# Block one of a two-block transformer: 22 of 32 gate strips moved out of the mixers into a stage of seven-product pairs behind the input norm

## The diff under test

gate_tiles(...) of the four mixers now covers 10 gate strips in place of 32 (2, 2, 2 and 4, in place of 12, 5, 6 and 9), the tables of filler chunks and the leads are shorter to match, and first_group makes the other 22 strips as 11 pairs by GateSevens, ahead of its last half strip. The operand combinations of x are made by a new class FirstForms, on GpSimd, VectorE and ScalarE while the rwkv strips are made. A pair is 7 products of 12 matmuls of 128x512. Left out below: the reuse of semaphores under new names (Signals.renew) and the buffers' addresses.

```diff
+class FirstForms:
+    MADE, SPLIT = ("t1", "t3", "t2", "t4"), ("t2", "t3", "t4")
+    READ = {"t1": 4, "t3": 3, "t2": 5, "t4": 5}
+    def __init__(self, core, sig, x_in, low, his):
+        self.c, self.sig, self.x_in, self.his = core, sig, x_in, his
+        self.raw, self.los = ({n: x[:, k:k + 4, half(h)] for n, (k, h) in zip(self.MADE, GateForms.QUARTERS)} for x in (x_in, low))
+    x = GateForms.x
+    def whole(self, eng, h, k, end):
+        eng.wait_ge(self.sig["x_lo"], KT * h + end)
+        return eng.tensor_tensor(self.x_in[:, k:end, half(h)], self.c.xh[:, k:end, half(h)].bitcast(F32),
+                                 self.c.xl[:, k:end, half(h)].bitcast(F32), ALU.add)
+    def whole_pool(self, pool, h, k):
+        self.whole(pool, h, k, k + 2).then_inc(self.sig["x_whole"], 1)
+    def sum(self, dve, i):
+        x11, x12, x22, x21 = (self.raw[n] for n in self.MADE)
+        if i == 0:
+            self.whole(dve, 1, KT // 2, KT).then_inc(self.sig["gate_t"], 1)
+            return
+        out, x, y = ((x11, x12, x11), (x12, x22, x12), (x22, x22, x11), (x21, x21, x22))[i - 1]
+        dve.wait_ge(self.sig["x_whole"], self.sig.at("x_whole", 6))
+        dve.wait_ge(self.sig["gate_t"], self.sig.at("gate_t", i))
+        dve.tensor_tensor(out, x, y, ALU.subtract).then_inc(self.sig["gate_t"], 1)
+    def hi(self, act, name):
+        act.wait_ge(self.sig["gate_t"], self.sig.at("gate_t", self.MADE.index(name) + 2))
+        act.activation(self.his[name], self.raw[name], ACT.Copy).then_inc(self.sig["gate_t_hi"], 1)
+    def low(self, eng, name, k, end):
+        eng.wait_ge(self.sig["gate_t_hi"], self.sig.at("gate_t_hi", self.MADE.index(name) + 1))
+        eng.wait_ge(self.sig["gate_t"], self.sig.at("gate_t", self.READ[name]))
+        return eng.tensor_tensor(self.los[name][:, k:end, :], self.raw[name][:, k:end, :],
+                                 self.his[name][:, k:end, :].bitcast(F32), ALU.subtract)
+    def lo(self, dve, name):
+        self.low(dve, name, 0, 4).then_inc(self.sig["gate_t_lo"], 1)
+    def lo_pool(self, pool, k):
+        self.low(pool, "t1", k, k + 2).then_inc(self.sig["gate_t1_lo"], 1)
+    def ready(self, pe, name):
+        if name == "t1":
+            pe.wait_ge(self.sig["gate_t1_lo"], self.sig.at("gate_t1_lo", 2))
+        else:
+            pe.wait_ge(self.sig["gate_t_lo"], self.sig.at("gate_t_lo", self.SPLIT.index(name) + 1))
...
-            self.st.freed_held(pe, self.number(p, n) // 2, hold=1)
+            self.st.freed_held(pe, self.number(p, n) // 2, hold=self.hold)
...
+        def gates_by_sevens(n):
+            flat_place = lambda buf, i: [flat(buf[:, st.place(i)])[:, 512 * b:512 * b + 512] for b in range(2)]
+            slots = [*(more_raw[:, i, :] for i in range(4)), *flat_place(core.wr, n - 1)]
+            places = [(more_w[:, 0, :], more_w[:, 1, :]), *zip(flat_place(core.wh, n - 2), flat_place(core.wl, n - 2)),
+                      *zip(flat_place(core.wh, n - 1), flat_place(core.wl, n - 1))]
+            feed = Feed(sig, slots, places, w_sums, Freed(st, sig, n, own=4))
+            forms = FirstForms(core, sig, raw, low, t_his)
+            def quarter(k0, h):
+                return (lambda k: core.xh[:, k0 + k, half(h)]), (lambda k: core.xl[:, k0 + k, half(h)])
+            x = {"b11": quarter(0, 0), "b21": quarter(4, 0), "b22": quarter(4, 1), **{t: forms.x(t) for t in FirstForms.MADE}}
+            sevens = GateSevens(core, st, sig, feed, forms, x, sum(p is not None for p in st.places), 0)
+            for i in range(gate_tiles[0], gate_tiles[1], 2):
+                sevens.plan(a["w_in"], GATE0 + i * P, gates, (i - KT) * P)
+            feed.elsewhere.update(range(1, sevens.count))
+            st.feeds.append(feed)
+            return feed, sevens, forms
...
+        HELD = 2 * KT - 1
+        for n, (h, j) in enumerate(strips):
+            if n == HELD:
+                st.hold()
+                feed, sevens, forms = gates_by_sevens(st.held)
             i = st.strip(col_strip(a["w_in"], RWKV0 + j * P, 0))
             tiles[h, j] = (st.tile(i), i)
...
+            st.load(sp, 6)
+            feed.fetch(sp, 3)
+            st.load_held(sp)
+            feed.fetch(sp, len(feed.loads) - 1)
             st.load(sp, len(st.strips))
...
-            for h, j in strips:
+            for n, (h, j) in enumerate(strips):
                 t, i = tiles[h, j]
+                if n == HELD:
+                    for p in range(sevens.count):
+                        sevens.tensor(pe, p)
+                if n >= HELD:
+                    sevens.left(pe, n - HELD)
...
-            mixes(2 * KT - 8)
+            mixes(1)
+            forms.hi(act, "t1")
+            feed.hi(act, 0)
+            mixes(1)
+            forms.hi(act, "t3")
+            mixes(1)
+            forms.hi(act, "t2")
+            mixes(2)
+            forms.hi(act, "t4")
+            mixes(1)
+            for u in (1, 2):
+                feed.hi(act, u)
+            mixes(1)
+            for u in (3, 4):
+                feed.hi(act, u)
+            def resume(act, n):
+                if n in (4, 6):
+                    at = st.held + (n - 4) // 2
+                    st.hi(act, st.ends[at - 2], at + 1, True)
+            for p in range(sevens.count):
+                sevens.scalar(act, p, (lambda n: resume(act, n)) if p == sevens.count - 1 else None)
+            sevens.store(act, sevens.count - 1, "c12")
+            mixes(1)
+            sevens.all_stored(act)
...
-            shifts(2 * KT - 8)
+            forms.sum(dve, 0)
+            for i in range(1, 5):
+                forms.sum(dve, i)
+                shifts(1)
+            for name in FirstForms.SPLIT:
+                forms.lo(dve, name)
+                shifts(1)
+            for p in range(sevens.count):
+                sevens.vector(dve, p)
+            shifts(1)
...
-            for h, j in strips:
+            for n, (h, j) in enumerate(strips):
+                if n == HELD:
+                    for u in (3, 4):
+                        feed.lo(pool, u)
+                    for p in range(sevens.count):
+                        sevens.gpsimd(pool, p)
+                    for i in range(2):
+                        at = st.held + i
+                        st.lo(pool, st.ends[at - 2], at + 1, True)
                 st.lo(pool, tiles[h, j][0])
+                if 2 <= n < 8:
+                    forms.whole_pool(pool, *((0, 0), (0, 2), (0, 4), (0, 6), (1, 0), (1, 2))[n - 2])
+                if n == KT:
+                    feed.lo(pool, 0)
+                if n in (KT + 3, KT + 4):
+                    forms.lo_pool(pool, 2 * (n - KT - 3))
+                if n == KT + 5:
+                    for u in (1, 2):
+                        feed.lo(pool, u)
...
-    slot = first_group(nc, core, a, k, z, col_strip(w, HGRN0, 0), col_strip(w, HGRN0 + 512, 0))
+    slot = first_group(nc, core, a, k, z, gates, (10, 32), col_strip(w, HGRN0, 0), col_strip(w, HGRN0 + 512, 0))
...
-        gate_tiles(fill, range(12))
+        gate_tiles(fill, range(4, 6))
...
-        gate_tiles(fill, range(12, 17))
+        gate_tiles(fill, range(6, 8))
...
-        gate_tiles(fill, range(17, 23))
+        gate_tiles(fill, range(8, 10))
...
-        gate_tiles(fill, range(23, 32))
+        gate_tiles(fill, range(4))
...
-                            dict(norm=3, tr1=8, tr2=1, J2=1, J4=1, J8t=1, X4=1, X8=2, TW16=1, Y16=1, TW32=2, Y32=1, TW64=2,
-                                 Y64=1, TA=2, TAt=1, PP=1, c0=2, c1=1, c2=1, c3=1, U=1, y=1, bg=1),
-                            for_hgrn, (col(GLA0 + 512),), (col(GLA0),), [(zt[:, n, :], rows(z_hgrn, n)) for n in (2, 0, 4)], 15)
+                            dict(norm=1, tr1=3, tr2=1, J2=1, J4=1, J8t=1, X4=1, TW16=1, Y16=1, TW32=1, Y32=1, TW64=2,
+                                 Y64=1, TA=1, c0=1, bg=1),
+                            for_hgrn, (col(GLA0 + 512),), (col(GLA0),), [(zt[:, n, :], rows(z_hgrn, n)) for n in (2, 0, 4)], 10)
...
-                              lambda n: dict(var=1, l0=12 if n == 0 else 5, l1=1, l2=1, l3=1, l4=1, l5=1, l6=1, l7=1, kt=3,
-                                             psi=2, y=3 if n == 0 else 2) | (dict(l0=3, kt=4, psi=3) if n == 2 else {}),
+                              lambda n: dict(var=1, l0=5 if n == 0 else 2, l1=1, l2=1, l3=1, l4=1, l5=1, l6=1, l7=1, kt=2,
+                                             psi=2, y=3 if n == 0 else 1),
...
-                              lambda n: dict(var=1, l0=9 if n == 0 else 5, l1=1, l2=1, l3=1, l4=1,
-                                             l5=1, l6=1, l7=1, kt=2 if n == 0 else 3, psi=2, y=3)
-                              | (dict(l0=3, kt=4, psi=3) if n == 1 else {}),
-                              for_ret, (col(GATE0 + 23 * P),), (col(GATE0 + 24 * P),),
+                              lambda n: dict(var=1, l0=3 if n == 0 else 2, l1=1, l2=1, l3=1, l4=1,
+                                             l5=1, l6=1, l7=1, kt=2, psi=1, y=1),
```

(74 more changed lines are left out.)

## What the kernel has to compute

```python
x = layer_norm(x, ln_in_w, ln_in_b)
z = x @ w_in[i]                         # 1024 x (ret, rwkv, gla, hgrn columns + 4 * 1024 gate columns)
z_ret, z_rwkv, z_gla, z_hgrn, z_gate = split_cols(z, GROUP_COLS)
branches = (retnet_branch(z_ret), rwkv7_branch(z_rwkv, ...), gla_branch(z_gla, ...), hgrn2_branch(z_hgrn, ...))
merged = jnp.zeros_like(x)
for n in range(N_BRANCH):
    gate = jax.nn.sigmoid(z_gate[..., n * D_MODEL:(n + 1) * D_MODEL])
    merged = merged + gate * (branches[n] @ w_branch[i, n])
x = layer_norm(ALPHA * x + merged @ w_mix_out[i], ln_mix_w[i], ln_mix_b[i])
# then a convolutional FFN, and a second block with attention, pooling and an MLP
```

## Baseline

| what | before |
|---|---|
| time, median of 3 runs | 3287.34 us (3284.38 to 3288.77) |
| the profiled execution, its time | 3288.68 us |
| the profiled execution, its span | 3286.5 us |
| granted TensorE clock, mean | 0.997 |
| TensorE (PE) busy | 3244.4 us, 99% |
| VectorE (DVE) busy | 1872.9 us, 57% |
| ScalarE (ACT) busy | 1347.6 us, 41% |
| GpSimd (POOL) busy | 1352.3 us, 41% |
| L291, the filler's matmuls | 3 x 832, first at 120.8 us, last at 997.2 us |

### Profiler output for the unedited kernel

One profiled execution on the slowest core, in us unless ns is written; L12 is line 12 of the kernel. 1 busy time (PEld: TensorE's weight loads), 2 busy tenths in 40 slices (PEclk: granted clock), 3 DMA queues, 4 the chain that ended last, 5 costly groups with the idle time before them and its releaser, 6 DMA issues.

```text
span 3286.5 us, 48647 instructions
## 1 busy us (share of the span) xinstructions
PE 3244.4 (99%) x19042; PEld 2622.2 (80%) x19042; DVE 1872.9 (57%) x2504; ACT 1347.6 (41%) x2153; POOL 1352.3 (41%) x850
## 2 busy tenths in 40 slices
PE   9999999999999999999999999999999999999998
PEld 7877787777778878888788878888886888888886
DVE  6333425646446779777783446434663266555678
ACT  5333324343224464333443355224423353445444
POOL 4312124545322846544525654541112665454102
PEclk9999999999999999999999999999999999999999
DMA  4221213232537323333563344332343332345664
GB/s 129 75 65 59 69 56 114 79 100 72 147 93 247 114 80 101 97 106 100 200 200 100 94 120 123 103 117 87 114 133 108 121 96 80 120 157 196 217 194 148
DMA packets 413346, 388.83 MB, mean 118 GB/s; under 512 B 23584, under 2 KB 329632, under 8 KB 410304
## 3 DMA queue, kind: packets, MB, share of 16 engines
q1 hardware_dynamic: 386208, 341.68, 33.8%
q10 hardware_dynamic: 26912, 44.05, 3.9%
HBM read 295.58 MB, written 90.08 MB: 117 GB/s over the span
## 4 chain that ended last, share of the span: by engine, by line
PE 45%; DVE 3%; ACT 1%; issue 1%; POOL 0%; DMA 0%; DVEq 0%; ACTq 0%
PE psum L2152 18%; PE psum L5169 9%; PE psum L2792 8%; PE psum L3404 5%; PE psum L1737 2%; PE psum L1780 1%; PE psum L2828 1%; DVE ffn_form_lo L5158 0%; PE psum L1767 0%; DVE conv L3167 0%; DVE acc L5205 0%; ACT w_hi L2084 0%; PE psum L1755 0%; PE psum L1757 0%; DVE w_lo L2686 0%
## 5 line engine op out<-in xcount | busy, mean ns | idle before, releaser
L2103 POOL TENSOR_TENSOR w_lo<-w_raw,w_hi 128x1024 fp32r<-128x1024 f32 (+1 forms) x226 | 548.1, 2425 | 964.0 <-ACT w_hi L2084 962.0
L2084 ACT ACTIVATE w_hi<-w_raw 128x1024 fp32r<-128x1024 f32 (+1 forms) x227 | 234.6, 1034 | 396.2 <-PE psum L2152 338.9
L291 PE MATMUL psum<-x_hi,w_hi 128*128 128x512 f32 x832 | 355.0, 427 | 3.1 <-ACT gate L335 3.0
L291 PE MATMUL psum<-x_hi,w_lo 128*128 128x512 f32 x832 | 326.9, 393 | 0.0
L291 PE MATMUL psum<-x_lo,w_hi 128*128 128x512 f32 x832 | 326.4, 392 | 0.0
L2152 PE MATMUL psum<-x_hi,w_hi 128*128 128x512 f32 x816 | 312.6, 396 | 3.7 <-DVE w_lo L2112 1.9
L2152 PE MATMUL psum<-x_lo,w_hi 128*128 128x512 f32 x816 | 308.0, 390 | 0.0
L2152 PE MATMUL psum<-x_hi,w_lo 128*128 128x512 f32 x816 | 307.9, 390 | 0.0
L2686 POOL TENSOR_TENSOR w_lo<-w_raw,w_hi 128x512 fp32r<-128x512 f32 x117 | 159.0, 1360 | 127.5 <-ACT w_hi L2659 117.3
L291 PEld LDWEIGHTS psum<-x_hi,w_hi 128*128 128x128 f32 x832 | 156.8, 188 | 48.8 <-issue 14.9
L2152 PEld LDWEIGHTS psum<-x_hi,w_hi 128*128 128x128 f32 x816 | 153.2, 188 | 39.9 <-issue 5.1
(11 more groups left out here) (849 smaller groups left out, 7997.2 us busy)
## 6 DMA issues: line engine op xcount, KB each, us to landing
w_raw<-in_w_in SPq DMA_DIRECT2D x99, 512.0 KB, 4.5
merge_raw<-gates ACTq DMA_DIRECT2D x48, 512.0 KB, 4.7
x_raw<-mlp_forms SPq DMA_DIRECT2D x76, 256.0 KB, 3.4
gates<-gate SPq DMA_DIRECT2D x32, 512.0 KB, 3.0
w_raw<-in_w_mlp_out SPq DMA_DIRECT2D x54, 256.0 KB, 3.3
mlp_forms<-mlp_staged SPq DMA_DIRECT2D x13, 1024.0 KB, 3.9
w_raw<-in_w_ffn_up SPq DMA_DIRECT2D x24, 512.0 KB, 3.9
ffn_x_raw<-ffn_forms SPq DMA_DIRECT2D x46, 256.0 KB, 3.7
```

What stands on the lines that cost most here:

```text
L291: last = pe.matmul(bank, w[:, k, :], x[:, k, half(h)], start=(k == 0 and j == 0), stop=(k == KT - 1 and j == 2))
L2084: act.activation(self.view(self.c.wh, i), self.view(self.c.wr, i), ACT.Copy).then_inc(self.sig["w_hi"], 1)
L2103: pool.tensor_tensor(self.view(self.c.wl, i), self.view(self.c.wr, i), self.view(self.c.wh, i).bitcast(F32), ALU.subtract).then_inc(self.s ...
```

## Expected

The prediction took TensorE to bound the kernel: 3287 us, less 38 for matmuls, plus 44 in rwkv, 12 in the linear mixers and 3 at the dense stage, gave 3308 us, between 3270 and 3335 us.

## On the chip

Slower: a run takes 4.2% more time than it did.

| what | before | after |
|---|---|---|
| time, median | 3287.45 us (3284.38 to 3288.77, 4 runs) | 3425.24 us (3421.84 to 3433.15, 4 runs) |
| ratio, 95% interval | 1 | 1.0424 (1.0402 to 1.0446): 138 us slower |
| the profiled execution, its time and span | 3288.68 us, 3286.5 us | 3433.15 us, 3431.4 us |
| granted TensorE clock, mean | 0.997 | 0.979 |

The first lines of the page of the changed kernel: each engine's busy time, then TensorE's busy share in 40 slices.

What follows compares the result with a forecast made beforehand.

Steps and rivals of the forecast that it cites:

- A dense matmul costs 0.226 us, the 11 pairs 209 us, and the strips taken out 239 us.: Matmul cost on TensorE: 22 strips leave the mixers and 11 pairs of 84 matmuls are added, 38 us gained with the late-burst estimate.
- the further 8 us put down to filler bursts that start late: In the mixers, an estimated saving of another 8 us, since filler bursts between small matmuls start late.
- The rwkv mixer exposes 44 us, 11 us in each of its four units.: In the rwkv mixer, steps that lose filler leave TensorE waiting some 11 us a unit, 44 us in four units.
- tr1 3.8 us a unit and norm 1.9: In each rwkv unit, five chunks taken from tr1 and two from norm, against 3.5 us of slack, expose 5 us.
- the state steps: In each rwkv unit, these have 0.9 us of slack and lose a 1.36 us chunk three times, exposing 1.4 us.
- X8, TAt, PP and y: In each rwkv unit, these steps lose their only cover and expose about 1.1 us each, estimated from evictions.
- "I allow 12 us for all three" linear mixers.: In hgrn, gla and ret, 12 us exposed in all, judged from the slack of hgrn's kt operand.
- The clock was put at nothing.: For the whole kernel, the prediction had no term for a change of TensorE's granted clock.
- 3 us for the dense stage's surroundings.: At the dense stage, 3 us lost where splits, stores and buffers meet.
- The way to the other side that the prediction named: Chains start earlier, exposing 20 us instead of 59, kernel 3269 us; chance of faster by over 0.2% 0.31.

## Afterwards

### Why the prediction was wrong

The forecast was 3308 us: slower, by 21 us. It is slower, by 138 us. The filler is the gate-strip and z-strip matmuls put ahead of the steps of the four mixers (rwkv and the three linear ones hgrn, gla and ret), to keep TensorE at work while it would wait for results. The main cause is that the mixers gave back only 89 us of the 239 us of filler matmuls taken out of them (92 us in a kernel that had only this half of the change and left the 22 strips uncomputed), while the dense stage that makes the same strips costs 209 us of matmuls and 20 us around them (231.5 us in a kernel that had only this stage). The filler had been running in the shadow of the mixers' serial chains. The seven products for eight save only 30 us.

Term by term:

- **A dense matmul costs 0.226 us, the 11 pairs 209 us, and the strips taken out 239 us.** Right. The dense stage ran full at 0.228 us a matmul and a clock of 1.00. No run shows by itself the further 8 us put down to filler bursts that start late.
- **The rwkv mixer exposes 44 us, 11 us in each of its four units.** Right in kind and close in the waits, too small in the loss. TensorE's waits there are 48 us. By the step names of the diff's filler tables they are: tr1 3.8 us a unit and norm 1.9 (5 had been forecast for both), the state steps 1.4 (1.4), and X8, TAt, PP and y 4.1 together (4.4). One row was misread: the operand taken for tr1's was tr2's, and tr1's slack was 2.9 us and not 3.5. But 108.5 us of strips (ten) left the mixer and it shrank by only 21.7 us (370.2 to 348.5), a loss of 87 us. Besides the waits, TensorE's busy time fell by only 68 us, since what was left of its work ran slower. With useless matmuls in its waits, and so at the full clock, the mixer took 324 us: that is 62 us more than 370.2 - 108.5, which is the cost of the chains, and the other 24.5 us are the clock.
- **"I allow 12 us for all three" linear mixers.** This is the step that failed most. Twelve strips, 130 us, left them, and they shrank by 67.5 us (507 to 439.5): 63 us were lost, and their idle TensorE time rose from 12 to 66 us. The allowance rested on one row, the kt step of hgrn with 4.3 us of slack, and that step did keep slack at the place looked at (1.65 us). The waits came at the level steps (26 us in hgrn and gla, of which 20 in three waits ahead of a unit's first level step), at the y steps (16 us) and at ret's psi (7 us). The prediction used no row of these, and at the level steps TensorE had already waited 14 times, 5.5 us in all, in the kernel before.
- **The clock was put at nothing.** Once TensorE had gaps, the granted clock fell to 0.90 in rwkv and 0.93 to 0.96 in the others. Kept up by useless matmuls it is worth 24.5 us in rwkv and 2 us in ret; in hgrn and gla no run raised it enough to tell. The whole kernel got 19 us faster with 232 matmuls more.
- **3 us for the dense stage's surroundings.** They are 20 us, of which 16 are idle time of TensorE. The stage itself runs full, but the sums and splits ahead of it load VectorE, ScalarE and GpSimd while they split the rwkv strips' weights, and TensorE waited 11 us for one of these splits and 3.8 us for another behind the stage. With the first weight block's split and sums moved five strips later the first wait shrank to 4.8 us, another of 3.6 us came in, and the time stayed at 3425.0 us. So the order of this piece of work is not the cause; which of the added work is, stays open.

The sum with the measured terms: -239 + 209 for the matmuls, + 62 and + 63 for the chains (the 63 with whatever the clock costs in the linear mixers), + 24.5 for the clock in rwkv and + 20 around the dense stage are 140 us. With 5 us behind the mixers, which no run explains, this is the 145 us between the two profiled executions; the medians differ by 138 us.

The way to the other side that the prediction named was that chains start earlier as the filler ahead of them goes, so that only 20 us are exposed in all. It did not come: the waits in rwkv alone are 48 us.

Two things stay open. One is which engine sets the pace of hgrn and gla now: GpSimd is the one that TensorE's rows name most, but no run made its work shorter. The other is how much of the loss would go if the filler that is left stood elsewhere: only one set of tables for it was run.

### What to carry to other kernels

Before moving filler out of a latency-bound stage (one that waits for results and not for TensorE), ask how long that stage takes without it. Time taken out comes back only where the chains have slack. Here 37% of it did (89 of 239 us), where 87% (209 of 239) was needed to break even on the matmuls alone, and 96% (229 of 239) with what came on top. Read the slack at every kind of step from which a chunk is taken, not at one, and check which instruction makes the operand of that step, as one buffer name can serve several. A stage in which TensorE begins to idle also pays in clock; useless matmuls in its waits bought back 19 us and, where they raise the clock, tell the clock from the waits.

### What the hardware showed that was not expected

**The clock falls though TensorE is busy for most of the time.** TensorE in the rwkv mixer of the changed kernel, in steps of 4 us (busy us, count, granted clock, DMA share, GB/s):

```profile
412.00:416.00 4.00, 2.79 (x25) 1.00 0.00 0
416.00:420.00 4.00, 2.80 (x15) 0.52 0.00 0
420.00:424.00 4.00, 4.00 (x25) 0.63 0.02 4
```

The first stretch holds one wait of 1.2 us, ahead of TAt, and TensorE was busy for the other 2.79 of 4 us at the full 2.4 GHz. The next stretch was granted 0.52, next to the lower level of 1.2 GHz, and holds the 1.2 us wait ahead of PP; the third, with TensorE busy throughout, was still at 0.63. So short waits cost more than their own time. The Trainium skill ("TensorE: Matmul & The Clock Gate", Part 1) tells of a gate with two levels that goes by how busy TensorE has recently been; the trace agrees with the two levels.

**VectorE and GpSimd block each other.** In the changed kernel, ahead of the dense stage, and in the kernel before:

```profile
114.57 2.40 POOL L3372 TENSOR_TENSOR x_in_lo<-x_in,first_t_hi 128x1024 fp32r<-128x1024 f32 x1
...
114.78 2.21 DVE L3843 TENSOR_TENSOR rwkv_z<-rwkv_z,first_carry 128x1 f32<-128x1 f32 x1 [2.42 <-ACT rwkv_z L3851]
```

```profile
113.80 0.16 DVE L3744 TENSOR_TENSOR rwkv_z<-rwkv_z,first_carry 128x1 f32<-128x1 f32 x1 [4.62 <-ACT rwkv_z L3752]
```

In the changed kernel an add of one column took 2.21 us and ended with GpSimd's instruction; with GpSimd at rest the same add took 0.16 us in the kernel before, as did the one at 109.35 us in the changed kernel. The other way round, a GpSimd subtract of 128x1024 that started at 110.34 us, 0.26 us after a VectorE subtract of 2.28 us, took 4.27 us, where one of the same shape took 2.40 us at 116.93. The Trainium skill ("SBUF — State Buffer", the section on SBUF's two separate sides) says that the two engines share a pair of ports, which one of them holds for a whole instruction, and the other waits, when VectorE's has two SBUF inputs and GpSimd's reads SBUF; the trace agrees: the add has two, and the subtract beside it reads SBUF. So work given to both engines at once, as the sums and splits of this change are, overlaps less than one would think. How much of the 20 us around the dense stage comes from this was not measured.
